# Projection blocks of two chunks alternated, and two more moved ahead of the next chunk's squarings

**Profiler page.** The page is one execution under the profiler, slowest core; times in us unless marked ns, Lnnn a source line. Parts: engine busy times, 40 slices in busy tenths (PEclk is TensorE's granted clock), DMA queues, the critical chain, the costliest instruction groups (busy, mean ns, idle before and its releaser), DMA issues.

```text
span 806.4 us, 15105 instructions; the slowest of 8 cores (796.8 to 806.4 us)
## 1 busy us (share of the span) xinstructions
PE 774.0 (96%) x4984; PEld 403.0 (50%) x4984; DVE 566.0 (70%) x641; ACT 405.5 (50%) x643; POOL 213.3 (26%) x281
## 2 busy tenths in 40 slices
PE   6879999999799999999999999999999999999996
PEld 4656545555365644444444544445445444444443
DVE  5554777878687776799999989989999905323332
ACT  4246779594655576565555555645555403111112
POOL 7002111305021221353443444444434400000000
PEclk9989999999899999999999999999999999999998
DMA  8988944796476773231131221321311473622211
GB/s 191 167 221 204 234 118 106 185 215 132 154 131 181 169 194 131 40 58 33 30 58 32 37 52 32 53 38 31 56 29 30 84 180 99 216 104 105 79 64 67
DMA packets 39555, 87.50 MB, mean 109 GB/s; under 512 B 18579, under 2 KB 19091, under 8 KB 39334
## 3 DMA queue, kind: packets, MB, share of 16 engines
q1 hardware_dynamic: 31556, 57.28, 24.4%
q0 software_dynamic: 7488, 28.84, 21.1%
q10 hardware_dynamic: 434, 0.42, 0.2%
HBM read 80.90 MB, written 19.71 MB: 125 GB/s over the span
## 4 chain that ended last, share of the span: by engine, by line
PE 84%; DMA 5%; issue 4%; DVE 3%; ACT 2%; POOL 1%; SPq 1%; DVEq 0%; ACTq 0%; POOLq 0%
PE ps L1123 35%; PE ps L1331 19%; PE ps L697 14%; PE ps L864 6%; DMA arena<-xp 5%; PE ps L751 4%; PE ps L1163 3%; ACT arena L508 2%; DVE arena L512 2%; PE ps L1355 1%; SPq L496 1%; PE ps L766 1%; PE ps L655 1%; DVE arena L524 1%; POOL arena L496 0%
## 5 line engine op out<-in xcount | busy, mean ns | idle before, releaser
L1123 PE MATMUL ps<-arena 128*128 128x512 bf16 x1408 | 308.5, 378 | 0.8 <-ACT arena L508 0.3
L508 ACT ACTIVATE arena<-arena 128x168 f32<-128x168 f32 (+8 forms) x224 | 155.5, 700 | 238.9 <-DVE arena L517 132.1
L512 DVE SCALAR_TENSOR_TENSOR arena<-ps,arena 128x1020 f32<-128x1020 f32 (+2 forms) x200 | 234.3, 1191 | 17.2 <-ACT arena L508 8.4
L1123 PEld LDWEIGHTS ps<-arena 128*128 128x128 bf16 x1408 | 135.5, 97 | 162.8 <-issue 1.6
L512 DVE SCALAR_TENSOR_TENSOR arena<-arena 128x168 f32<-128x168 f32 (+11 forms) x217 | 190.0, 882 | 38.1 <-POOL arena L818 13.8
L697 PE MATMUL ps<-arena 128*128 128x384 bf16 (+1 forms) x960 | 165.5, 332 | 10.7 <-ACT arena L508 7.8
L1331 PE MATMUL ps<-arena 128*128 128x512 bf16 x704 | 152.1, 379 | 0.0
L517 POOL TENSOR_TENSOR arena<-arena 128x1020 bf16<-128x1020 f32 (+2 forms) x88 | 118.1, 1343 | 112.3 <-DVE arena L512 85.8
L508 ACT ACTIVATE arena<-ps,arena 128x1020 f32<-128x1020 f32 (+2 forms) x112 | 109.2, 987 | 49.6 <-PE ps L1123 49.4
L517 DVE TENSOR_TENSOR arena<-ps,arena 128x512 f32<-128x512 f32 (+4 forms) x99 | 60.9, 618 | 101.5 <-PE ps L1331 81.6
L697 PEld LDWEIGHTS ps<-arena 128*128 128x128 bf16 x960 | 94.5, 102 | 73.7 <-issue 21.9
(11 more groups left out here) (47 smaller groups left out, 243.9 us busy)
## 6 DMA issues: line engine op xcount, KB each, us to landing
arena<-xp SPq DMA_DIRECT2D x26, 512.0 KB, 5.1
arena<-wup POOLq DMA_DIRECT2D x22, 512.0 KB, 5.7
arena<-arena SPq DMA_DIRECT2D x96, 104.0 KB, 4.5
x2d<-arena SPq DMA_DIRECT2D x17, 512.0 KB, 3.3
arena<-x2d SPq DMA_DIRECT2D x17, 512.0 KB, 5.5
yp<-arena SPq DMA_DIRECT2D x15, 512.0 KB, 2.7
arena<-wdn POOLq DMA_DIRECT2D x11, 512.0 KB, 5.2
arena<-xp POOLq DMA_DIRECT2D x6, 512.0 KB, 22.1
```

The lines of the kernel that those rows point to most:

```text
L508: P.add("act", lambda e: e.activation(out=out, in_=in_, func=func, **kw), reads=reads, writes=writes, after=after, c=c - 60.0, table=TABLE ...
L512: P.add("dve", lambda e: e.scalar_tensor_tensor(out=out, in0=in0, scalar=scalar, in1=in1, op0=op0, op1=op1), reads=reads, writes=writes, c ...
L1123: ins = e.matmul(ps[:, b, :], lhsT=wv[:, k, 128 * gv:128 * gv + 128], rhs=h2T[:, k, c0:c0 + 512], start=(k == 0), stop=(k == 7))
```

**Old kernel.**

| | before |
|---|---|
| median of 3 runs | 805.95 us (805.85 to 806.11) |
| the profiled execution | 807.98 us, span of its slowest core (core 4) 806.4 us |
| spans of the 8 cores | 796.8 to 806.4 us |
| mean granted clock of TensorE by core | 0.984 (core 4) to 0.996 |
| TensorE busy, core 4 | 774.0 us, 96% |
| VectorE, ScalarE, GpSimd busy | 70%, 50%, 26% |
| chain that ended last | TensorE 84%, DMA 5%, issue 4%, VectorE 3% |

**Computes.**

```python
h = rmsnorm(x, norm_mix_g)
a_val, a_gate, b_gate, c_gate, b_in = split(h @ w_in)            # 1024 -> 5 x 512
u  = a_val * sigmoid(a_gate)
ya = beta_a * silu(head_layernorm(causal_dwconv31(u) + b_conv_a))
yb = beta_b * b_gate * causal_dwconv3(c_gate * b_in)
x  = x + concat(ya, yb) @ w_out
h  = rmsnorm(x, norm_ffn_g)
gate, val = split(causal_dwconv3(h @ w_up))                      # 1024 -> 2 x 2816
x  = x + (silu(gate) * val) @ w_down
y  = rmsnorm(x, norm_final_g)
```

**Modification.** Five things. The blocks of A of chunks 0 and 1 alternate, with the transposes of chunk 1 behind the first block, and the eight warming groups of matmuls go. Blocks 0 and 1 of B of chunk 1 come ahead of the first convolutions of chunk 0, and the squarings of chunk 2 behind its first statistics; blocks 2 and 3 come at the end of that round. A zero fill moves behind the issues of the first loads on GpSimd, and two small loads go from ScalarE's queue to SyncE's. The scheduler models two DMA servers, and a lag for two late loads. Tiles 0 and 1 of chunk 1 are copied out by ScalarE rather than VectorE, and the last tile of chunk 5 by VectorE (chunk 4 is transposed by DMA in both kernels).

```diff
-    DMA_RATE = 320.0
+    DMA_RATE = (320.0, 170.0)
...
-                server = max(server, t + c) + o.nbytes / self.DMA_RATE
-                o.end = server + self.DMA_NS
+                k = o.dma[:2] == "u4"
+                server[k] = max(server[k], t + c) + o.nbytes / self.DMA_RATE[k]
+                o.end = server[k] + self.DMA_NS + o.lag
...
-    for n in range(2):
-        memset("pool", ubf[n], 0.0, [f"ubh{n}"] + [f"ub{n}_{c}" for c in range(4)])
+    memset("pool", ubf[0], 0.0, ["ubh0"] + [f"ub0_{c}" for c in range(4)])
...
-    dma("act", prm, prm_in, writes=["prm"], pool="c")
-    dma("act", wc_s, wc4, writes=["wc_s"], pool="c")
+    dma("sp", prm, prm_in, writes=["prm"], pool="c")
+    dma("sp", wc_s, wc4, writes=["wc_s"], pool="c")
...
+    memset("pool", ubf[1], 0.0, ["ubh1"] + [f"ub1_{c}" for c in range(4)], after=["i32s"])
...
-        trans(..., dve=(i < 2))
+        trans(..., dve=(i == 0 or (i, t) == (1, 2) or (i >= 4 and t == 2)))
...
-    load_xn(2, eng="pool", after=["wA0"])
-    dma("pool", wB[3]..., winb[3], writes=["wB3"], pool="wb", n=4, after=["wA0"])
+    dma("pool", wB[3]..., winb[3], writes=["wB3"], pool="wb", n=4, after=["wA0"], lag=4000.0)
+    load_xn(2, eng="pool", after=["wA0"], lag=5000.0)
...
-    for c in range(4):
-        stA(0, c)
-        if c == 0:
-            keep_warm(8, [f"ps{a_bank[(0, 0)]}"])
-    halo(0)
+    stA(0, 0)
     setup_cb()
     for t in range(3):
         hn1(1, t)
         T1(1, t)
+    stA(0, 1)
+    stA(1, 0)
+    stA(0, 2)
+    stA(1, 1)
+    stA(0, 3)
+    stA(1, 2)
+    stA(1, 3)
+    halo(0)
...
         if i == 0:
-            for c in range(4):
-                stA(1, c)
             halo(1)
             for c in range(4):
                 stB(0, c)
             bconv_state(0)
-            for t in range(3):
-                sq1(2, t)
-            root(st1, 0, 3, "st1")
-            for t in range(3):
-                hn1(2, t)
-                T1(2, t)
+            stB(1, 0)
+            stB(1, 1)
         conv(i, 0)
         conv(i, 1)
...
         stats(i, 0)
         stats(i, 1)
+        if i == 0:
+            for t in range(3):
+                sq1(2, t)
+            root(st1, 0, 3, "st1")
...
+        if i == 0:
+            for t in range(3):
+                hn1(2, t)
+                T1(2, t)
         if i == 1:
-            stB(1, 2)
-            stB(1, 3)
             bconv_state(1)
...
-        if i != 1:
-            stB(max(i, 1), 2 if i else 0)
+        if i > 1:
+            stB(i, 2)
...
-        if i != 1:
-            stB(max(i, 1), 3 if i else 1)
         if i > 1:
+            stB(i, 3)
             bconv_state(i)
...
         ln_fin(i, 3)
+        if i == 0:
+            stB(1, 2)
+            stB(1, 3)
```

More of the change, by code:

```diff
@@ L38 @@
 class Op:
-    __slots__ = ("eng", "fn", "dma", "all", "deps", "sem", "val", "cost", "table", "nbytes", "pos", "name", "beg", "end")
+    __slots__ = ("eng", "fn", "dma", "all", "deps", "sem", "val", "cost", "table", "nbytes", "pos", "name", "beg", "end", "lag")
     def __init__(self, eng, fn, dma, cost, table, nbytes, name):
@@ L53, in __init__ @@
         self.pos = 0
+        self.lag = 0.0
         self.beg = 0.0
@@ L122, in schedule @@
         table = None
-        server = 0.0
+        server = [0.0, 0.0]
         for op in self.ops:
@@ L490, in fsz, with dma @@
         return n
-    def dma(eng, out, in_, reads=(), writes=(), pool="m", n=4, after=()):
+    def dma(eng, out, in_, reads=(), writes=(), pool="m", n=4, after=(), lag=0.0):
         i = dcount.get(pool, 0)
@@ L495, in dma, with memset @@
         nb = out.shape[0] * fsz(out) * (2 if pool == "u4" else 4)
-        return P.add(eng, lambda e: e.dma_start(out=out, in_=in_), reads=reads, writes=writes, after=after,
+        op = P.add(eng, lambda e: e.dma_start(out=out, in_=in_), reads=reads, writes=writes, after=after,
                      dma=f"{pool}{i % n}", c=600.0 if eng == "pool" else 450.0, nbytes=nb, name=f"dma {pool}")
-    def memset(eng, ap, val, writes):
-        P.add(eng, lambda e: e.memset(ap, val), writes=writes, c=100.0 + 0.9 * fsz(ap), name="memset")
+        op.lag = lag
+    def memset(eng, ap, val, writes, after=()):
+        P.add(eng, lambda e: e.memset(ap, val), writes=writes, after=after, c=100.0 + 0.9 * fsz(ap), name="memset")
     TABLES = {AF.Silu: "silu", AF.Tanh: "silu", AF.Sqrt: "sqrt"}
@@ L548, in build, with load_xn @@
     xn_slot = {}
-    def load_xn(i, eng="sp", early=False, after=()):
+    def load_xn(i, eng="sp", early=False, after=(), lag=0.0):
         for t, (kind, col, nt, row) in enumerate(CHUNKS[i][2]):
@@ L558, in load_xn @@
             ap, key = xn_slot[(i, t)]
-            dma(eng, ap[0:nt, :], x_src(kind, row, nt), writes=[key], pool=f"{key}_{eng}", n=1, after=after)
+            dma(eng, ap[0:nt, :], x_src(kind, row, nt), writes=[key], pool=f"{key}_{eng}", n=1, after=after, lag=lag)
     load_xn(0)
@@ L671, in T1 @@
             return
[L672 to L681, removed]
+        trans(hn_of[(1, i, t)], nt, hT[i % 2][:, :, col:col + nt], f"hT{i % 2}_{t}", dve=(i == 0 or (i, t) == (1, 2) or (i >= 4 and t == 2)))
     tmp_n = {"i": 0}
@@ L700, in mm8 @@
         return f
-    a_bank = {}
     def stA(i, c):
@@ L709, in stA @@
         P.add("pe", mm8(bg, n, wA[c], 0, i), reads=[f"wA{c}"] + hk, writes=[f"ps{bg}"], c=8 * (n / 2.4 + 9), name=f"A{i}{c}g")
-        a_bank[(i, c)] = bv
         P.add("pe", mm8(bv, n, wA[c], 128, i), reads=[f"wA{c}"] + hk, writes=[f"ps{bv}"], c=8 * (n / 2.4 + 9), name=f"A{i}{c}v")
@@ L723, in halo, with spread @@
         cp("pool", ub[q][:, :, 0:30], ub[p][:, :, n:n + 30], [f"ubh{p}"] + [f"ub{p}_{c}" for c in range(4)], [f"ubh{q}"])
-    def spread(i):
+    def spread(i, after=()):
         p = i % 2
@@ L730, in spread @@
                 dma("sp", U[32 * s:32 * s + 32, q].rearrange("p c n -> p (c n)"), ubf[p][32 * q:32 * q + 32, 8 * s:8 * s + 4 * UW],
-                    reads=[f"ubh{p}"] + [f"ub{p}_{c}" for c in range(4)], writes=[f"{nm}_{s}{q}"], pool="u4", n=16)
+                    reads=[f"ubh{p}"] + [f"ub{p}_{c}" for c in range(4)], writes=[f"{nm}_{s}{q}"], pool="u4", n=16, after=after)
     def sample_u():
@@ L898, in build @@
         T1(0, t)
-    load_xn(2, eng="pool", after=["wA0"])
-    dma("pool", wB[3].rearrange("p k n -> p (k n)"), winb[3], writes=["wB3"], pool="wb", n=4, after=["wA0"])
+    dma("pool", wB[3].rearrange("p k n -> p (k n)"), winb[3], writes=["wB3"], pool="wb", n=4, after=["wA0"], lag=4000.0)
+    load_xn(2, eng="pool", after=["wA0"], lag=5000.0)
     setup_rest()
```

**Effect.** Run time stayed within half a per cent, down by 0.32%.

| | before | after |
|---|---|---|
| median of the runs | 805.54 us (6 runs) | 802.82 us (6 runs) |
| ratio, with its 95% interval | | 0.9968 [0.9954, 0.9981] |
| profiled execution | 807.98 us | 802.80 us |
| spans of the 8 cores | 796.8 to 806.4 us | 798.1 to 801.3 us |
| median of the 8 spans | 800.4 us | 800.0 us |

The kernel became 0.32% faster, about 2.7 us, where 7.4 us had been forecast. The profiled executions differ by 5.2 us, since the one before fell above its own median; the ratio is the measure. One of the six runs after, 911.55 us, had the clock of four cores held down, and the ratio leaves it out.

The account below looks back on a forecast made before the run. TensorE was taken to set the pace between gaps in the first 90 us and to be full behind that. 8.1 + 1.8 - 2.5 = 7.4 us off 805.95 gave about 798.5 us, range 793.5 to 804.5.

Parts of the forecast that it names:

- the handing over of copies: Two copies handed from VectorE to ScalarE, and the last one handed back: counted as nothing.
- The gap of 4.26 us with the half clock behind it: At 50.7 us, after the projections: bank copies no longer queue behind the load, worth 4.3 + 3.1 + 0.7 = 8.1 us.
- The 1.8 us for the alternating blocks: Alternating blocks of chunks 0 and 1 let each weight serve twice, taking up the 1.76 us weight wait at 26.4 us.
- The warming groups: Eight groups, 2.88 us, leave the path; TensorE mostly waits for weights and transposes there anyway, so counted as nothing.
- The 2.5 us taken off for slices that come later: First convolutions of chunk 0: two B blocks fewer between them and later slice copies cost 2.5 us.
- the way to a slower kernel: Without warming, clock halves at 18 us; two 4 us halvings and a 4 us slice wait leave 808 us; slower 0.07.
- What TensorE gains or loses early should arrive at the end nearly whole.: Changes in the first 90 us should reach the end, since TensorE is full behind that (20.00 of 20.00 us, 140 to 160).

**Why the kernel gained 2.7 us and not 7.4.**

The gain comes from one copy out of PSUM that had been counted as nothing. With the last transposes of chunk 5 copied out by VectorE, and nothing else changed, the kernel took 800.69 us, ratio 0.9954 [0.9939, 0.9969]. With everything but that copy it took 804.77 us, ratio 1.0005 [0.9994, 1.0017]. ScalarE held this copy behind a squaring, two other copies and a table load, TensorE waited 2.11 us for it on every core, and the 32 matmuls behind ran partly at half the clock on five of the eight cores (6.97 to 7.73 us, against 5.36). These numbers stood in the timeline before the change; the forecast looked only at the first 90 us, and took the handing over of copies as nothing. That the kernel came out faster, and inside the range of 793.5 to 804.5 us, is therefore luck: the terms that the forecast did count came to nothing together. Step by step:

- The gap of 4.26 us with the half clock behind it, reckoned as a gain of 8.1 us because "the bank copies no longer queue behind the load". The mechanism was right: ScalarE no longer waits for the rows of chunk 2 there. The gain did not come, because TensorE then stood 12.04 us (10.7 to 13.3 over the cores) at the first convolution, waiting for its slices, the pieces of projection A's result that the DMA copies for it. The forecast took the two B blocks to stand ahead of it, as in the order of calls. The order of calls is only a priority, and the second DMA server in the scheduler's costs let the slices land early on paper. With that server alone undone, the B blocks stood ahead, no wait was left at the first convolution, and the kernel took 797.64 us, ratio 0.9927 [0.9898, 0.9955].
- The 1.8 us for the alternating blocks. It held about: the first 200 matmuls of the projections ended at 24.86 + 23.75 = 48.61 us, against 26.40 + 24.28 = 50.68 us before (47.8 against 49.2 us in the median of the cores), with no wait of 1.76 us for a weight between them. Other parts of the change act there too, and no run separates them.
- The warming groups (matmuls without use, 2.88 us), counted as nothing. In their place TensorE waits 1.59 us and 0.75 us, and the 8 matmuls of 272 columns behind take 1.97 us where 16 took 2.01 before: half the clock. About nothing is right.
- The 2.5 us taken off for slices that come later. The sign was right; the wait was 12.0 us. The forecast had named it, at 4 us, only as the way to a slower kernel.
- "What TensorE gains or loses early should arrive at the end nearly whole." This is the step that failed most, for losses as for gains. With the 12 us wait taken away by letting the two convolutions read other data, all orders kept, the ratio was 0.9958 [0.9943, 0.9973], not to be told from 0.9968 [0.9954, 0.9981] with the wait. The same slices then held GpSimd for 13.98 us at a copy of the 30 columns that the next chunk needs (the halo), and with it VectorE and TensorE. With GpSimd's order changed too, so that this copy came later, TensorE's idle time from 48 to 70 us fell from 11.5 to 1.0 us and rose from 0.8 to 11.9 us from 70 to 100 us, where ScalarE stood up to 13.9 us for the rows of chunk 3; the ratio was 0.9975 [0.9962, 0.9989]. Only when these squarings, too, read data already there did the time fall, to 795.00 us, ratio 0.9881 [0.9864, 0.9897].

So the main cause of the small outcome is that, up to about 95 us, time won by TensorE runs into transfers: the slices of chunk 0, the last of which landed at 58.6 to 61.0 us, and the rows of chunk 3. Each engine stands at the first instruction in its queue that needs such data. In the changed kernel the wait stood at the slices (12.04 us), and behind it TensorE was idle for 0.8 us of 70 to 100 us; with that wait taken away it stood at the rows. The time at which the rows land is not fixed either: in the changed kernel they had landed 4.1 to 5.5 us before ScalarE came to them, and when the engines ran ahead they were asked for 5 to 10 us earlier and landed later, 0.2 us behind the 2 MB of output weights issued just ahead of them. TensorE's busy share behind that, 20.00 of 20.00 us from 140 to 160 us, says that it bounds the kernel there, not that time won ahead of it is kept. The Trainium skill, page "Perfetto Trace Analysis", section "Optimization Strategy", advises to look at the gaps of the engine that matters, to find what blocks each, and to make that start sooner or end faster. The runs agree as far as they go: a gap closed from the waiter's side, with the transfer as late as ever, gave nothing (0.9958 against 0.9968). What the kernel gains when the output weights are asked for behind the rows was not tried.

What stays open: with the second DMA server undone the kernel gains 0.73%, some 6 us, against the kernel before; with the scheduler told instead that the slices land 6 us later it gains nothing (804.77 us, ratio 1.0000 [0.9989, 1.0011]), although both put the first convolutions behind the same B blocks. The former has the halo copy later, and asks for the first rows of chunk 3 ahead of the others, so that they landed at 69 to 73 us in place of 88 to 93; ScalarE then stood 4.7 to 8.2 us, at the second squaring. These were not separated.

**What to carry to other kernels.**

Before a gap is counted as gain, ask what the engines behind it will meet next: follow the same transfer into every queue that waits for it, and look for the next instruction that waits for a later transfer. A gap is worth its length only if the work behind it is not waiting for the next arrival, or will not be once the gap is closed. Where a scheduler orders the work by costs of its own, read the order that it makes, not the order of the calls. And a short wait that stands on every core with a slow clock behind it on most, here 2.11 us for one copy, can be worth more than the large gap beside it.

**What the runs showed of the chip that was not expected.**

- A slice of 104 KB took 12.5 us from issue to landing in the median while the DMA share was 1.02 to 1.05, and 4.2 us over the whole run.
- Rows asked for 5 to 10 us earlier landed 0.3 to 8.0 us later (89.4 to 94.5 us in place of 86.5 to 90.2), when 2 MB of weights on GpSimd's queue were issued just ahead of them.
- Within one execution the cores differ by up to 6 us, and by and large those that wait longer for rows end later. In the profiled execution of the kernel told that the slices land 6 us later, cores 0, 2, 4 and 6 waited 0 to 1 us for the first rows of chunk 3 and had spans of 795.9 to 797.8 us; cores 1, 3, 5 and 7 waited 1.1 to 3.6 us and had spans of 800.6 to 801.9 us. Other executions of the same kernel do not split by odd and even cores. Why the rows land later on some cores was not looked into.
